# One channel chunk of a 31-tap depthwise convolution computed on GpSimd instead of VectorE

**Profiler page.** One profiled execution on the slowest core, in us unless ns is written; L12 is line 12 of the kernel. 1 busy time (PEld: TensorE's weight loads), 2 busy tenths in 40 slices (PEclk: granted clock), 3 DMA queues, 4 the chain that ended last, 5 costly groups with the idle time before them and its releaser, 6 DMA issues.

```text
span 2631.7 us, 23385 instructions
## 1 busy us (share of the span) xinstructions
PE 2320.5 (88%) x7780; PEld 1235.7 (47%) x7780; DVE 1433.9 (54%) x3734; ACT 681.5 (26%) x1633; POOL 606.8 (23%) x566
## 2 busy tenths in 40 slices
PE   6999999989999999899889988888878878788776
PEld 3456553455645465448645444444334433343332
DVE  0010222045531877421676777777777677677775
ACT  2000013115421134412233222223222232222222
POOL 0002000010000000000243434444434444344441
PEclk8999999999999989999999999999999999999899
DMA  8101432100111200031599999999999999999996
GB/s 336 64 32 64 192 133 91 36 29 1 40 64 64 100 33 33 32 146 63 204 414 393 420 421 422 421 422 419 421 422 421 422 421 422 422 421 421 422 421 265
DMA packets 83942, 657.19 MB, mean 250 GB/s; under 512 B 9410, under 2 KB 9698, under 8 KB 11378
## 3 DMA queue, kind: packets, MB, share of 16 engines
q0 software_dynamic: 75760, 549.07, 50.5%
q1 hardware_dynamic: 8066, 106.65, 10.4%
HBM read 653.58 MB, written 2.10 MB: 249 GB/s over the span
## 4 chain that ended last, share of the span: by engine, by line
PE 55%; DMA 32%; DVE 8%; ACT 2%; issue 2%; POOL 0%; SPq 0%; DVEq 0%; POOLq 0%; PEldq 0%; ACTq 0%
DMA arena<-in_peer_uv,newton 30%; PE psum L587 21%; PE psum L1223 10%; PE psum L673 3%; PE psum L1099 2%; DMA arena<-in_weights 2%; DVE arena L2296 2%; PE psum L1164 1%; PE psum L827 1%; PE psum L1035 1%; PE psum L881 1%; PE psum L1192 1%; DVE arena L2274 1%; DVE small L2275 1%; PE psum L835 1%
## 5 line engine op out<-in xcount | busy, mean ns | idle before, releaser
L1223 PE MATMUL psum<-arena 128*128 128x512 f32 x2048 | 964.8, 619 | 216.5 <-ACT arena L1626 213.9
L2296 DVE CUSTOM_DVE_ANT_0 arena<-arena 128x1024 f32<-128x1024 f32 x512 | 620.6, 1223 | 287.2 <-DMA arena<-in_peer_uv,newton 283.1
L2456 POOL DMA_INDIRECT arena<-in_peer_uv,newton x512 | 564.5, 1103 | 838.7 <-PE psum L1223 714.2
L1223 PEld LDWEIGHTS psum<-arena 128*128 128x128 f32 x2048 | 392.0, 197 | 701.5 <-issue 697.2
L587 PE MATMUL psum<-arena 128*128 128x512 f32 (+2 forms) x1440 | 550.5, 543 | 14.2 <-ACT arena L1376 5.1
L587 PEld LDWEIGHTS psum<-arena 128*128 128x128 f32 (+1 forms) x1440 | 270.7, 189 | 291.9 <-issue 281.0
L1308 ACT ACTIVATE arena<-psum 128x512 f32<-128x512 f32 (+10 forms) x316 | 166.6, 546 | 671.5 <-PE psum L587 307.0
L1626 ACT ACTIVATE arena<-ident,newton 128x128 f32<-128x128 f32 x512 | 177.8, 394 | 267.1 <-DVE newton L2305 265.2
L1617 ACT ACTIVATE arena<-arena 128x2 f32<-128x2 f32 (+1 forms) x258 | 52.5, 203 | 663.1 <-DVE arena L2296 663.1
L1192 PE MATMUL psum<-arena 128*128 128x256 f32 x480 | 122.3, 380 | 2.8 <-DMA arena<-in_weights 2.3
L1192 PEld LDWEIGHTS psum<-arena 128*128 128x128 f32 x480 | 91.0, 190 | 64.1 <-issue 54.4
(11 more groups left out here) (318 smaller groups left out, 2043.9 us busy)
## 6 DMA issues: line engine op xcount, KB each, us to landing
arena<-in_weights SPq DMA_DIRECT2D x48, 2048.0 KB, 8.8
arena<-in_peer_uv,newton POOLq DMA_INDIRECT x512, 25.0
arena<-in_xin SPq DMA_DIRECT2D x1, 3072.0 KB, 27.6
arena<-in_fnet_w POOLq DMA_DIRECT2D x1, 2048.0 KB, 21.3
arena<-in_cmp_w POOLq DMA_DIRECT2D x1, 2048.0 KB, 7.6
out<-arena SPq DMA_DIRECT2D x4, 512.0 KB, 12.0
arena<-in_pool_band POOLq DMA_DIRECT2D x1, 1280.0 KB, 11.3
arena<-in_dft_l POOLq DMA_DIRECT2D x1, 1028.0 KB, 13.4
```

Of the source, the lines that this page charges most:

```text
L1223: ins = mm(bank(j_y[t][q]), DIAG[i % 4], ROW[ROW_PLACE[i]][:, D + 512 * q:D + 512 * q + 512], start=first, stop=last)
L2296: v.tensor_tensor_reduce(out=u, in0=u, in1=HNT[ITEM_TILE[i // 16]][:, :], scale=1.0, scalar=0.0, op0=ALU.mult, op1=ALU.add, accum_out=DOTS ...
L2456: g.indirect_dma_start(out=ROW[ROW_PLACE[i]][:, :], out_offset=None, in_=a["peer_uv"], in_offset=bass.IndirectOffsetOnAxis(ap=IDX[:, n, e: ...
```

**Timings so far.**

| what | before |
|---|---|
| median of 3 runs | 2636.47 us |
| the profiled execution: its own time | 2634.02 us |
| the profiled execution: its span in the trace | 2631.7 us |
| TensorE busy | 2320.5 us (88%) |
| VectorE busy | 1433.9 us (54%) |
| ScalarE busy | 681.5 us (26%) |
| GpSimd busy | 606.8 us (23%) |
| mean granted TensorE clock | 0.965 of full speed |
| chain that ended last, by engine | PE 55%, DMA 32%, DVE 8%, ACT 2% |

**Computes.**

```python
CONV_WIDTH = 512
CONV_KERNEL = 31

def conformer_conv(a, b, w_dw, b_dw, ln_g, ln_b):
    u = a * jax.nn.sigmoid(b)
    y = lax.conv_general_dilated(
        u, w_dw[:, None, :], window_strides=(1,), padding=[(CONV_KERNEL - 1, 0)],
        dimension_numbers=('NWC', 'WIO', 'NWC'), feature_group_count=CONV_WIDTH)
    y = layernorm(y + b_dw, ln_g, ln_b)
    return jax.nn.silu(y)
```

**Change tried.** The fourth channel chunk is taken out of VectorE's loop and given to GpSimd, which starts on it after the gated input is formed and the mask's load is issued. GpSimd does the first tap as one `tensor_scalar`, and each of the other 30 as two instructions: a product into a buffer `PART`, and a `tensor_tensor` that adds it to the accumulator, each waiting for the one before. VectorE keeps 93 instructions: 77 before the rotary embedding and one in each of the first 16 attention steps. At step 16 VectorE waits for GpSimd's last sum and passes the signal on to the layer norm.

```diff
             def conv_taps(n):
 
                 for _ in range(n):
-                    if conv[0] == 4 * TAPS:
+                    if conv[0] == 3 * TAPS:
                         return
-                    tap, c = divmod(conv[0], 4)
+                    tap, c = divmod(conv[0], 3)
                     src = UC[:, c, tap:tap + L]
...
-                        dve.wait_ge(S["conv_tap"], conv[0] - 3)
+                        dve.wait_ge(S["conv_tap"], conv[0] - 2)
                         ins = v.scalar_tensor_tensor(out=CACC[:, c, :], in0=src, scalar=w, in1=CACC[:, c, :],
                                                      op0=ALU.mult, op1=ALU.add)
...
-            conv_taps(4 * TAPS - 32)
+            conv_taps(3 * TAPS - 16)
...
                 if p < 16:
-                    conv_taps(2)
+                    conv_taps(1)
+                if p == 16:
+                    dve.wait_ge(S["pool_y"], 1)
+                    dve.sem_inc(S["conv_y"], 1)
...
             pool.wait_ge(S["uc_ready"], 4)
             load(MASK[:, :], "mask", "mask_loaded")
+            for tap in range(TAPS):
+                src = UC[:, 3, tap:tap + L]
+                w = vec[:, vcol["conv_w"] + 3 * TAPS + tap:vcol["conv_w"] + 3 * TAPS + tap + 1]
+                if tap == 0:
+                    ins = g.tensor_scalar(CACC[:, 3, :], src, w, vc("conv_b", 3), ALU.mult, ALU.add)
+                else:
+                    pool.wait_ge(S["pool_tap"], 2 * tap - 1)
+                    g.tensor_scalar(PART, src, w, None, ALU.mult).then_inc(S["pool_tap"], 1)
+                    pool.wait_ge(S["pool_tap"], 2 * tap)
+                    ins = g.tensor_tensor(CACC[:, 3, :], CACC[:, 3, :], PART, ALU.add)
+                ins.then_inc(S["pool_y" if tap == TAPS - 1 else "pool_tap"], 1)
```

More of the change, by code:

```diff
@@ L359, in build @@
             lora_sq lora_ready k_rope_ready p_max p_ready pt_used nsa_const_loaded pos_loaded angles cos_sin rooted
-            uc_ready conv_pad conv_tap conv_y cmp_exp cmp_first cmp_ready cmp_pt_used mix_conv
+            uc_ready conv_pad conv_tap conv_y pool_tap pool_y cmp_exp cmp_first cmp_ready cmp_pt_used mix_conv
             mem_loaded mem_sq mem_ready subk_loaded fin_loaded idx_ready select_step topk_max topk_exp u_dotted
```

**Predicted.** TensorE was taken to bound the stretch before the attention; with turns, VectorE ends 45 us late, which less 2.6 us saved gives about 2678. Most of that was taken: 2668 us, range 2632 to 2692.

**Outcome.** Slower: a run takes 0.99% more time than it did.

The changed kernel takes 2661.98 us, the median of 5 runs (2657.96 to 2663.09), beside 2636.47 before (2635.36 to 2636.95): 25.5 us more, a ratio of 1.0099 with a 95% interval of 1.0087 to 1.0110.

A forecast was written before the change was run, and what follows sets the result against it.

The forecast's parts named there:

- The 10 us of taps taken out ahead of the attention only lengthen an idle time: Before the attention: VectorE already idles 8.47 us until TensorE's first scores, so taking 15 taps (10 us) out there saves nothing.
- Half of the taps in the attention go, worth 2.6 us: In the attention: taps are 5.3 us of the chain from 920 to 1024 us; half go, saving about 2.6 us.
- A product is about 0.8 us and the 60 operations about 62, done near 925: GpSimd's chunk: 30 sums at 1.258 us, 30 products at 0.8; undisturbed, done some 100 us before step 16 needs it.
- They take turns, and VectorE is stretched by up to the length of GpSimd's work: Ahead of the rotary embedding: VectorE's 77 taps (51 us) stretch by up to GpSimd's 62 us, ending near 976.
- 45 us after the scores could start, and nothing behind hides it: At the attention's start: the 13 us rotary embedding ends near 989, 45 us after the scores could start, a delay nothing hides.

**Why the prediction was right, and where its sizes were off.**

The prediction said slower, 2668 us in a range of 2632 to 2692, and the kernel took 2661.98, 25.5 us more than before.

The main cause: GpSimd's products and sums hold up VectorE's taps, which have two SBUF inputs each, and VectorE's rotary embedding behind them, so that the attention starts 25.2 us later. With GpSimd's 30 products and sums left out, and VectorE's program untouched, the taps ahead of the rotary embedding took 49.1 us instead of 84.2 and the kernel 2632.96 us, 2.1 less than the kernel before beside it. With GpSimd busy for 106 us with memsets, which read nothing, they took 49.1 us as well. The disturbance of the taps needs GpSimd's reads; it isn't GpSimd's work as such, and it isn't VectorE's shorter rotation over three chunks.

Point by point:

*The 10 us of taps taken out ahead of the attention only lengthen an idle time*: right. With GpSimd's taps left out VectorE idled 8.29 us ahead of the rotary embedding and 9.90 behind it, both for TensorE.

*Half of the taps in the attention go, worth 2.6 us*: undisturbed, the whole saving measured 2.1 us, with an interval (0.9983 to 1.0003) that holds zero. In the change itself it did not show: the stretch from the first scores to the output projection grew from 151.3 to 153.8 us. The granted clock is the likelier reason. Each row gives a stretch, its length, the busy time (and number of instructions) of PE, PEld, DVE, ACT and POOL, then the granted clock as a share of full speed, the DMA's share and its GB/s; first the changed kernel, then the kernel before:

```profile
950.60:971.45 20.85, 16.68 (x83) 15.75 (x83) 18.52 (x20) 3.87 (x7) 16.92 (x11) 0.50 0.00 0
971.45:1057.00 85.55, 80.94 (x499) 51.38 (x500) 53.59 (x196) 38.93 (x121) 0.00 (x0) 0.84 0.07 26
```

```profile
935.77:944.24 8.47, 7.17 (x68) 6.58 (x68) 0.00 (x1) 3.56 (x7) 0.00 (x0) 1.00 0.51 215
944.24:1030.00 85.76, 78.51 (x512) 49.54 (x512) 65.57 (x221) 41.03 (x128) 0.00 (x0) 0.90 0.07 26
```

In the changed kernel TensorE ran at half clock, its lower level of 1.2 GHz, after having waited 17.87 us. In the first 86 us of the attention the mean is 0.84, where the kernel before has 0.90. Four more kernels have VectorE's new program and no GpSimd reads in that stretch. With GpSimd's taps left out, and with its sums alone, the stretch took 148.1 us at a mean of 0.94 in its first 86 us; with its products alone, and with memsets, 154.1 and 154.5 us at 0.84. So the length goes with the clock; why it rose earlier in some is open, and what the taken-out taps are worth there is not shown.

*A product is about 0.8 us and the 60 operations about 62, done near 925*: the worst-sized term. The product was priced from a copy. With GpSimd started only when VectorE had done its first 77 taps, a product took 1.57 us and a sum 1.27 while VectorE stood idle: with their gaps about 90 us for the 30 pairs. Disturbed, the pairs took 102.1 us, up to 968.4, and so reached into the rotary embedding too.

*They take turns, and VectorE is stretched by up to the length of GpSimd's work*: the mechanism was right and the bound too high. The taps lost 35.1 us (84.2 less 49.1) and the rotary embedding 6.1 (19.1 less 13.0), 41 us in all, while GpSimd worked for 97. That the forecast came within 6 us of the result is in part luck: GpSimd's work was priced at 62 us where it needs about 90, and some 52 us of it were taken as lost to VectorE where 41 were. With the right price for a product the same reasoning would have forecast some 28 us more, about 2696, above its own range. By kind, from runs with one kind alone: 30 sums of two tensors cost the taps 27.9 us, 0.93 each, and 30 products of one tensor 13.0 us, 0.43 each. In the changed kernel three taps fit in the 3.43 us from one product to the next; undisturbed they take 1.99, so 1.44 is lost a pair, about the sum of 0.43 and 0.93. Rows of the rotary embedding in the changed kernel show which of VectorE's operations are hit; first VectorE, then GpSimd in the same time:

```profile
953.45 0.69 DVE L2060 TENSOR_TENSOR arena<-psum,arena 128x512 f32<-128x512 f32 x1
954.17 1.48 DVE L2061 TENSOR_TENSOR arena<-arena 128x512 f32<-128x512 f32 x1
955.68 1.06 DVE L2062 TENSOR_TENSOR arena<-arena 128x512 f32<-128x512 f32 x1
```

```profile
951.87 1.88 POOL L2437 TENSOR_SCALAR extra<-arena,vec 128x512 f32<-128x512 f32 x1
953.83 1.27 POOL L2439 TENSOR_TENSOR arena<-arena,extra 128x512 f32<-128x512 f32 x1
955.20 1.88 POOL L2437 TENSOR_SCALAR extra<-arena,vec 128x512 f32<-128x512 f32 x1
```

Line 2060 reads one operand from PSUM and takes its 0.69 us right over GpSimd's work. Lines 2061 and 2062 read two from SBUF, and take 1.48 and 1.06 instead of 0.69. The Trainium skill ("SBUF — State Buffer", section "Who interferes with whom") states that a VectorE instruction with two SBUF inputs contends with a GpSimd instruction that reads SBUF, not with one that only writes; the runs agree (77.0 us of taps beside sums, 49.1 beside memsets). The Trainium skill ("SBUF — State Buffer", section "SBUF: two separate sides") states that whichever starts first holds the shared ports for its whole instruction and the other fully blocks; a product of 1.57 us cost 0.43 and a sum of 1.27 us cost 0.93, so what was lost here is less than that.

*45 us after the scores could start, and nothing behind hides it*: right in kind. The lost 41 us met the 10 us of removed taps and 6.7 us of VectorE's former idle time (8.47 before, 1.74 after), and 25 us were left. Nothing behind took them back.

What the prediction did not see is a second path that came out at nearly the same point, and ended last. TensorE needs a PSUM bank that the rotary embedding's first piece frees; it idled 17.87 us for it, and its next 64 matmuls then took 13.91 us instead of 7.36, at a granted clock of 0.50 where the kernel before had 1.00. So TensorE started the scores at 970.5, while the rotary embedding had ended at 969.7, and VectorE idled 1.74 us for them. Counted from the convolution's start, these 64 matmuls began 17.8 us later than before and the scores 24.9: 17.8 us for the late bank and about 7 for the lower clock. With GpSimd's sums alone this path set the delay by itself: the rotary embedding was undisturbed and VectorE idled 7.14 us ahead of the scores, but TensorE had idled 10.00 us and ran at half clock. The scores came 17.3 us later than before, the attention took 148.1 us where it took 151.3, and the kernel lost 12.1 us.

Started later, after VectorE's first 77 taps, the same work for GpSimd costs 2640.12 us instead of 2661.98: most of the loss came from where the two engines met. The rest, 4.3 us over the kernel before beside it, lies in the attention, where they then met; how much of it is the lower clock there is not shown.

**What to carry to other kernels.**

Before you move work to GpSimd, look at what VectorE does beside it. Where VectorE reads two SBUF tensors and GpSimd reads SBUF, both slow down: here 30 taps of 0.66 us were taken off, and the other 74 ahead of the attention grew by 0.47 us each. A VectorE operation with one operand in PSUM kept its 0.69 us. Price the move with the sum of what each GpSimd operation costs its neighbour: 0.93 us a sum and 0.43 a product of 128x512 float32 make 40.8 us for the 30 pairs, and 41 were lost. Then look for the stretch in which VectorE waits anyway. And look at what the disturbed engine frees: a bank that comes late can idle TensorE, and here the idle time was paid a second time in its clock (17.87 us idle, then 6.6 us more for 64 matmuls).

**What the runs showed of the hardware that was not expected.**

GpSimd's `tensor_scalar` with one operation, a product into a buffer, took 1.57 us on 128x512 float32 with VectorE idle. Its first tap, a `tensor_scalar` with a product and a sum in one, took 0.76 just before, in the same run. Which difference matters (the form, the destination or the source) was not tried.

GpSimd's memsets left VectorE's two-input taps alone but not its `tensor_scalar` operations: in the attention's first 87 us line 2117 on 128x512 took 608 ns in the mean beside them and 542 without, and the small one of line 2105 250 ns and 169. With the whole change started later, so that GpSimd's products and sums ran in that stretch, line 2117 took 691 ns and line 2105 294. So some of VectorE's operations that read a single SBUF tensor are slowed beside GpSimd too.
